# The end of a decoder kernel: last expert item by halves, rows put back by one fp32 product, tile 0 normalized on TensorE

## The edit

In the last expert item, the products of the left half (bank 6) come first and raise `e_side`; ScalarE waits for that with its left half, and for the whole item with its right one. It scales each half into a plain fp32 tile `y_slot`, and then copies the norm's bias into the bank just read. `scatter` is one fp32 product where it was two fp32r ones. For tile 0 the last pass is no longer VectorE's: ScalarE makes a diagonal matrix `by_root` of the reciprocal roots, TensorE multiplies the centered rows by it on top of the bias in banks 6 and 7, and ScalarE copies the sums to `h`. VectorE takes each tile's reciprocal within the tile's centering. The dummy products that keep TensorE busy (`keep_warm`) stand behind the scatters now and are three instead of five.

```diff
@@ -292,11 +292,11 @@
         eactTl = room(3072, 2, 4, P, of=arena_r)
         act = room(4096, 2, 512)
         esilu = room(5120, 2, 512)
-        yh = room(6144, D, of=arena_r)
-        yl = [room(at, 512, of=arena_r) for at in (4096 + 512, 5120 + 512)]
+        y_slot = room(6144, D)
         pick = room(7168, NT, P)
         put = room(7424, NT, P)
-        putT = room(7680, NT, P, of=arena_r)
+        putT = room(7680, NT, P)
+        by_root = pick[:, 0, :]
         zeros = room(12288, 512)
         xg = h[:, 0, :]
         ysb = h[:, 1, :]
...
@@ -612,7 +618,10 @@
                     store_rows(last)
                 expert_item(last, k, NE - 1)
             for n in range(4):
-                sp.wait_ge(h_ready, 12 + n + 1)
+                if n < 2:
+                    sp.wait_ge(out_copied, n + 1)
+                else:
+                    sp.wait_ge(h_ready, 12 + n - 1)
                 tt, cols = n // 2, slice(512 * (n % 2), 512 * (n % 2) + 512)
                 sp.dma_start(out[0, tt * P:tt * P + P, cols], h[:, tt, cols]).then_inc(done, 16)
             sp.wait_ge(done, 16 * 4)
...
@@ -951,15 +960,13 @@
                     act_e.activation(std[:, tt, 0:1], std[:, tt, 1:2], ACT.Sqrt).then_inc(std_ready, 1)
 
                 root(0)
-                if k < 3:
-                    turn_h(first, 0)
+                turn_h(first, 0)
                 root(1)
-                if k < 3:
-                    move_low(first, k)
-                    if k:
-                        split_weights((AT["q_b"], N_FIRST)[k - 1] + 2)
-                    turn_h(first, 1)
-                    load_norm(k + 1)
+                move_low(first, k)
+                if k:
+                    split_weights((AT["q_b"], N_FIRST)[k - 1] + 2)
+                turn_h(first, 1)
+                load_norm(k + 1)
 
             attention(JOBS_A, 0, 0, job_a, AT["out_a"], 0, False, along_a)
             split_weights(AT["out_a"] + 5)
...
@@ -1031,13 +1038,20 @@
                                              bank[4 + f % 2][:, :].rearrange("p (c n) -> p c n", c=4), ACT.Copy)\
                                  .then_inc(e_high, 1)
                         elif what == "y":
-                            expert_used(act_e, i, PER_EXPERT - 1)
                             if last:
                                 act_e.wait_ge(e_putT_moved, 1)
+                                act_e.wait_ge(ln_landed, 32 * 4)
+                                act_e.wait_ge(e_side, 1)
                                 for half in range(2):
-                                    act_e.activation(yh[:, 512 * half:512 * half + 512], bank[6 + half][:, :], ACT.Copy,
-                                                     scale=gate_slot[:, 0:1]).then_inc(e_y_high, 1)
+                                    cols = slice(512 * half, 512 * half + 512)
+                                    if half:
+                                        expert_used(act_e, i, PER_EXPERT - 1)
+                                    act_e.activation(y_slot[:, cols], bank[6 + half][:, :], ACT.Copy,
+                                                     scale=gate_slot[:, 0:1]).then_inc(e_y_scaled, 1)
+                                    act_e.wait_ge(e_y_scaled, half + 1)
+                                    act_e.activation(bank[6 + half][:, :], lnp[:, 1, cols], ACT.Copy).then_inc(biased, 1)
                             else:
+                                expert_used(act_e, i, PER_EXPERT - 1)
                                 act_e.wait_ge(y_stored, 16 * i + 1)
                                 act_e.activation(ysb[:, 0:512], bank[6][:, :], ACT.Copy).then_inc(e_y, 1)
                         elif what == "base" and last:
...
@@ -1056,7 +1070,23 @@
             with act_e.Fori(0, last) as i:
                 expert_step(i)
             expert_step(last, last=True)
-            norm_part(3, None)
+
+            def last_root(tt):
+
+                act_e.wait_ge(var_ready, NT * 3 + tt + 1)
+                act_e.activation(std[:, tt, 0:1], std[:, tt, 1:2], ACT.Sqrt).then_inc(std_ready, 1)
+
+            def copy_out(half):
+
+                act_e.wait_ge(out_summed, half + 1)
+                act_e.activation(h[:, 0, 512 * half:512 * half + 512], bank[6 + half][:, :], ACT.Copy).then_inc(out_copied, 1)
+
+            last_root(0)
+            act_e.wait_ge(rooted, 1)
+            act_e.activation(by_root, ident[:, :], ACT.Copy, scale=std[:, 0, 1:2]).then_inc(root_turned, 1)
+            copy_out(0)
+            last_root(1)
+            copy_out(1)
 
 
         @block.tensor
...
@@ -1540,13 +1570,19 @@
 
                 if n == 0:
                     pe.wait_ge(e_putT_moved, 1)
-                if n < 2:
-                    pe.wait_ge(e_y_low, n + 1)
+                tt, half = n // 2, n % 2
+                pe.wait_ge(e_y_scaled, half + 1)
                 pe.wait_ge(preloaded, 8 + n + 1)
-                tt, half = n // 2, n % 2
-                back = bank[BACK_BANK[n]][:, :]
-                pe.matmul(back, putT[:, tt, :], yh[:, 512 * half:512 * half + 512], start=False, stop=False, skip_group_check=True)
-                pe.matmul(back, putT[:, tt, :], yl[half], start=False, stop=True, skip_group_check=True).then_inc(e_back, 1)
+                pe.matmul(bank[BACK_BANK[n]][:, :], putT[:, tt, :], y_slot[:, 512 * half:512 * half + 512], start=False, stop=True,
+                          skip_group_check=True).then_inc(e_back, 1)
+
+            def scaled_rows(half):
+
+                pe.wait_ge(biased, half + 1)
+                pe.wait_ge(root_turned, 1)
+                pe.wait_ge(centered, half + 1)
+                pe.matmul(bank[6 + half][:, :], by_root, pre[:, 0, 512 * half:512 * half + 512], start=False, stop=True,
+                          skip_group_check=True).then_inc(out_summed, 1)
 
             def expert_step(i, last=False):
 
...
@@ -1561,12 +1597,14 @@
                     pe.wait_ge(split, n + 1 + PER_EXPERT * i)
                     if kind == "o":
                         wts = both(n, 2)
-                        for j in range(2):
-                            for side in range(2):
-                                ins = product(bank[6 + side][:, :],
-                                              [t[:, f % 2, 2 * half + j, :] for t in (eactTh, eactTl)],
-                                              [t[:, j, 512 * side:512 * side + 512] for t in wts],
-                                              (f == 0 and half == 0 and j == 0), (f == FT - 1 and half == 1 and j == 1))
+                        closing = last and k == PER_EXPERT - 1
+                        for j, side in [(0, 0), (1, 0), (0, 1), (1, 1)] if closing else [(0, 0), (0, 1), (1, 0), (1, 1)]:
+                            ins = product(bank[6 + side][:, :],
+                                          [t[:, f % 2, 2 * half + j, :] for t in (eactTh, eactTl)],
+                                          [t[:, j, 512 * side:512 * side + 512] for t in wts],
+                                          (f == 0 and half == 0 and j == 0), (f == FT - 1 and half == 1 and j == 1))
+                            if closing and (j, side) == (1, 0):
+                                ins.then_inc(e_side, 1)
                     else:
                         wts = both(n, 4)
                         for c in range(4):
...
@@ -1603,9 +1641,11 @@
             with pe.Fori(0, last) as i:
                 expert_step(i)
             expert_step(last, last=True)
-            keep_warm(4, 5)
             for n in range(4):
                 scatter(n)
+            keep_warm(4, 3)
+            for half in range(2):
+                scaled_rows(half)
 
 
         @block.vector
...
@@ -2072,13 +2112,7 @@
                             dve.wait_ge(e_high, i * FT + f + 1)
                             dve.tensor_tensor(eactTl[:, f % 2, :, :], bank[4 + f % 2][:, :].rearrange("p (c n) -> p c n", c=4),
                                               eactTh[:, f % 2, :, :].bitcast(F32), ALU.subtract).then_inc(e_low, 1)
-                        elif what == "y" and last:
-                            for half in range(2):
-                                dve.wait_ge(e_y_high, half + 1)
-                                dve.scalar_tensor_tensor(out=yl[half], in0=bank[6 + half][:, :], scalar=gate_slot[:, 0:1],
-                                                         in1=yh[:, 512 * half:512 * half + 512].bitcast(F32),
-                                                         op0=ALU.mult, op1=ALU.subtract).then_inc(e_y_low, 1)
-                        elif what == "y":
+                        elif what == "y" and not last:
                             expert_used(dve, i, PER_EXPERT - 1)
                             dve.wait_ge(y_stored, 16 * i + 1)
                             dve.tensor_copy(ysb[:, 512:1024], bank[7][:, :]).then_inc(e_y, 1)
...
@@ -2138,9 +2172,23 @@
                 for half in range(2):
                     dve.wait_ge(e_back, 2 * tt + half + 1)
```

(30 more changed lines are left out.)

## The program it belongs to

```python
ALPHA = (2 * DEPTH) ** 0.25
LN_EPS = 1e-5

def layer_norm(x, g, b):
    xf = x.astype(jnp.float32)
    mu = xf.mean(-1, keepdims=True)
    var = jnp.square(xf - mu).mean(-1, keepdims=True)
    return ((xf - mu) * lax.rsqrt(var + LN_EPS) * g + b).astype(x.dtype)

# moe_swiglu, in blocks of 128 rows sorted by expert
def expert_block(args):
    xblk, e = args
    g, u = jnp.split(xblk @ w_in[e], 2, axis=-1)
    return (jax.nn.silu(g) * u) @ w_out[e]
...
yb = (yb.astype(jnp.float32) * buf_w[:, None]).astype(h.dtype)
out = jnp.zeros((n_tok, d), h.dtype).at[buf_tok].add(yb)

# the layer, l = 1
ffn = moe_swiglu(h, moe_router[l // 2], moe_w_in[l // 2], moe_w_out[l // 2])
h = layer_norm(ALPHA * h + ffn, ln_g[l, 1], ln_b[l, 1])
```

## Where the time went without the edit

| | before |
|---|---|
| median of 3 runs | 1438.48 us |
| profiled execution, its own time | 1439.69 us |
| span of its profile | 1438.0 us |
| TensorE matmul busy | 1409.2 us, 98% |
| VectorE busy | 1158.1 us, 81% |
| ScalarE busy | 963.5 us, 67% |
| mean granted TensorE clock | 0.995 |
| chain that ended last | PE 93%, DVE 4%, ACT 2%, issue 1% |

### Profiler output for the unedited kernel

The page is one execution under the profiler, slowest core; times in us unless marked ns, Lnnn a source line. Parts: engine busy times, 40 slices in busy tenths (PEclk is TensorE's granted clock), DMA queues, the critical chain, the costliest instruction groups (busy, mean ns, idle before and its releaser), DMA issues.

```text
span 1438.0 us, 19640 instructions
## 1 busy us (share of the span) xinstructions
PE 1409.2 (98%) x7200; PEld 1176.4 (82%) x7200; DVE 1158.1 (81%) x1008; ACT 963.5 (67%) x901; POOL 81.3 (6%) x101
## 2 busy tenths in 40 slices
PE   8999999999989999999999999999999999999997
PEld 6877899998867788888888888888888888888885
DVE  5879555554667888898898888889889888889997
ACT  5656354433455677877877787787777778777774
POOL 2033100000031200000000000000000000000020
PEclk9999999999999999999999999999999999999999
DMA  9851269756605999999999999999999999999990
GB/s 317 214 157 60 88 208 356 270 176 192 189 30 183 335 396 395 387 394 378 366 397 375 370 390 380 374 380 394 372 369 396 370 366 397 380 377 381 396 345 30
DMA packets 206929, 443.18 MB, mean 308 GB/s; under 512 B 10752, under 2 KB 42528, under 8 KB 206880
## 3 DMA queue, kind: packets, MB, share of 16 engines
q1 hardware_dynamic: 200192, 425.22, 81.7%
q10 hardware_dynamic: 5536, 13.11, 2.5%
q0 software_dynamic: 1152, 4.19, 0.7%
HBM read 426.76 MB, written 15.73 MB: 308 GB/s over the span
## 4 chain that ended last, share of the span: by engine, by line
PE 93%; DVE 4%; ACT 2%; issue 1%; DMA 0%; DVEq 0%; SPq 0%; ACTq 0%
PE bank L1074 29%; PE bank L1076 28%; PE bank L1075 28%; PE bank L1584 2%; PE bank L1341 2%; PE bank L1091 1%; ACT arena L915 1%; PE bank L1308 1%; DMA ring<-in_w_in_a_dram 0%; PE bank L1535 0%; DVE wl L2127 0%; PE bank L1388 0%; DVE wl L1628 0%; PE bank L1526 0%; ACT wh L741 0%
## 5 line engine op out<-in xcount | busy, mean ns | idle before, releaser
L1074 PE MATMUL bank<-wh,arena_r 128*128 128x512 f32 x1432 | 564.0, 394 | 0.1
L2127 DVE TENSOR_TENSOR wl<-ring,wh 128x2048 fp32r<-128x2048 f32 x221 | 504.8, 2292 | 68.5 <-ACT wh L1005 67.8
L1076 PE MATMUL bank<-wl,arena_r 128*128 128x512 f32 x1432 | 558.0, 390 | 0.0
L1075 PE MATMUL bank<-wh,arena_r 128*128 128x512 f32 x1432 | 557.3, 389 | 0.0
L1005 ACT ACTIVATE wh<-ring 128x2048 fp32r<-128x2048 f32 x221 | 423.5, 1919 | 92.3 <-PE bank L1076 92.2
L1074 PEld LDWEIGHTS bank<-wh,arena_r 128*128 128x128 f32 x1432 | 268.9, 188 | 57.3 <-DVE wl L2127 3.5
L1076 PEld LDWEIGHTS bank<-wl,arena_r 128*128 128x128 f32 x1432 | 268.8, 188 | 56.9
L1075 PEld LDWEIGHTS bank<-wh,arena_r 128*128 128x128 f32 x1432 | 269.1, 188 | 53.9
L1628 DVE TENSOR_TENSOR wl<-ring,wh 128x2048 fp32r<-128x2048 f32 (+1 forms) x60 | 135.5, 2262 | 88.2 <-ACT wh L741 88.0
L741 ACT ACTIVATE wh<-ring 128x2048 fp32r<-128x2048 f32 (+1 forms) x63 | 119.2, 1894 | 102.9 <-PE bank L1076 99.3
L2127 DVE TENSOR_TENSOR wl<-arena,wh 128x2048 fp32r<-128x2048 f32 x64 | 146.5, 2292 | 19.9 <-ACT wh L1005 19.8
(11 more groups left out here) (281 smaller groups left out, 1212.3 us busy)
## 6 DMA issues: line engine op xcount, KB each, us to landing
ring<-in_moe_w_in_dram SPq DMA_DIRECT2D x168, 1024.0 KB
ring<-in_moe_w_out_dram SPq DMA_DIRECT2D x56, 1024.0 KB
arena<-in_moe_w_out_dram SPq DMA_DIRECT2D x40, 1024.0 KB, 8.9
slot<-in_moe_w_in_dram SPq DMA_DIRECT2D x32, 1024.0 KB, 8.5
arena<-in_moe_w_in_dram SPq DMA_DIRECT2D x24, 1024.0 KB, 7.3
ring<-in_dense_w_in_dram SPq DMA_DIRECT2D x22, 1024.0 KB
slot<-in_moe_w_out_dram SPq DMA_DIRECT2D x16, 1024.0 KB, 7.3
ring<-in_dense_w_out_dram SPq DMA_DIRECT2D x11, 1024.0 KB
```

Source lines behind the costliest of these rows:

```text
L1074: pe.matmul(out_, lh, rh, start=start, stop=False, skip_group_check=True)
L1075: pe.matmul(out_, ll, rh, start=False, stop=False, skip_group_check=True)
L1076: return pe.matmul(out_, lh, rl, start=False, stop=stop, skip_group_check=True)
L2127: dve.tensor_tensor(wl[:, n % SPLITS, :], slot_at[SLOT[k % PER_EXPERT]], wh[:, n % SPLITS, :].bitcast(F32), ALU.subtract).then_inc(split, 1)
```

## Timing with the edit

Run time stayed within half a per cent, down by 0.13%.

| | before | after |
|---|---|---|
| median | 1438.87 us, 20 runs (1436.76 to 1440.86) | 1436.92 us, 20 runs (1434.48 to 1438.71) |
| ratio | | 0.9987, 95% interval 0.9981 to 0.9993 |
| span of the profile | 1438.0 us | 1434.2 us |
| last expert product ends | 1424.02 | 1422.76 |
| from there to the end of the span | 13.98 us | 11.44 us |

The kernel became 1.95 us faster, 0.13%; the interval is 1.0 to 2.7 us. The profiled spans differ by 3.8 us, but 1.26 of that lies ahead of the end of the last expert product, where only the order of the last item's products was changed. So the changed part is read from the end of the last expert product, and there it is 13.98 - 11.44 = 2.54 us. Spans are given to 0.1 us, and differences between two of them are no finer than that.

The account below looks back on a forecast made before the run. The prediction took VectorE's tail behind the last expert product to set the end; hand-over -1.2, last pass -1.5, reciprocal +0.2 and stores -0.15 summed to -2.65 us, so 1435.8 us, between 1434.9 and 1436.9 in 8 cases of 10.

Parts of the forecast that it names:

- The hand-over from TensorE to VectorE: Behind the last expert product: left half scaled early, remainders gone, second statistics end near 1426.55, 1.2 us gained on the path.
- the put-back product: TensorE's fp32 product putting a half's rows back before the statistics: 512 columns take about 0.95 us.
- Tile 0's last pass: At the kernel's end: tile 0's last pass with its reciprocal leaves VectorE, removing 1.52 us.
- the reciprocal between the centering passes: On VectorE at the kernel's end: one reciprocal comes back between two centering passes, costing 0.15 to 0.2 us.
- The diagonal, the products and the copies out: On TensorE and ScalarE from about 1428 to 1431, under VectorE's statistics and centering of tile 1, ending about 1431.4.
- The stores: After the last pass: 256 KB each, 2.1 us to landing as before; the last may queue 0 to 0.3 us less.
- The sum: Over the kernel's end: -1.2 - 1.5 + 0.2 - 0.15 = -2.65 us, so 1435.8 us.
- The rival: Kernel's end: wide fp32 products near 2 us each, ScalarE's chain behind, tile 0 stored last, about 1439; chance of slower 0.03.

## Looking back

### Why the direction and the mechanism were right and the number too low

The main cause of the measured 1.95 us is a tail that is 2.54 us shorter: from the end of the last expert product to the end of the profiled span it was 13.98 us before and is 11.44 after. The median span over all executions fell by 2.45 us (1437.3 to 1434.85). The gain has two parts: VectorE starts earlier behind TensorE, and it has one pass less to do.

1. **The hand-over from TensorE to VectorE.** The prediction had the second statistics 1.2 us earlier, with the left half scaled under the right half's products and the put-back product at 0.95 us. Right in mechanism: they end 2.65 us behind the last expert product instead of 3.70, 1.05 less, and the fp32 products took 0.96 each. The small error, 0.12 us, is mostly in the products: the end of the second was put 1.83 us behind the last expert product, less than two of its own 0.95, and measured 1.92. ScalarE's scaling is not on the chain. With the left half taken up only at the end of the item the second statistics end 3.87 us behind the last product, later than the 3.70 before the change, and the device time was 1437.92 us, 1.00 above the changed kernel's. So the gain is the overlap; what the missing remainders would bring without the bias copies (0.60 us each in ScalarE's queue) is not shown. The dummy products that once stood ahead of the put-back products ended 0.52 us before these could start, so their move gained nothing. With the put-back products in fp32r, which drops the remainder of the rows, the tail is 10.83 us: their fp32 form keeps 0.6 us on the path. The Trainium skill, page "FP8 and Floating Point Precision", section "TensorE Precision Notes", gives true FP32 four passes through the array; the chain agrees, 0.96 us a product against 0.23 for an fp32r one of the same size.

2. **Tile 0's last pass.** The prediction took 1.52 us off VectorE and put 0.15 to 0.2 back for the reciprocal between the centering passes, 1.3 in all. Right: with this pass put back on VectorE, and the diagonal route gone, the tail is 12.89 us, so the pass was worth 1.45 (1.40 by the end of VectorE's last pass). The device time of that kernel was 1437.17 us, only 0.25 above the changed kernel's, with intervals of over 1 us, so the 1.4 us is shown by the traces and not by the device times. The diagonal, the products and the copies out ran from 1426.60 to 1429.69, while VectorE's chain reached the end of tile 1's centering only at about 1430.2. In that chain the reciprocal cost 0.07 us, not 0.15 to 0.2: it starts at 1426.41, while the pass ahead of it runs until 1426.49.

3. **The stores.** The prediction allowed 0 to 0.3 us for a shorter queue. From the end of VectorE's last pass to the end of the span it took 2.52 us before and 2.45 after. That is no more than the rounding of the spans, so nothing was gained there.

4. **The sum.** Predicted for the tail: -2.65 us. Measured to the end of VectorE's last pass: -1.05 (hand-over) - 1.42 (from the end of the second statistics to the end of the last pass, 7.76 us before and 6.34 after) = -2.47; to the end of the span, -2.54. This step held. The rival, products of 2 us and a tile 0 that is stored last, did not come: tile 0's stores are issued first.

5. **From the tail to the device time.** Here the prediction failed: 1435.8 us (1434.9 to 1436.9) against 1436.92. It took the whole gain of the tail off the device time, so a change of the time outside the span stood at nothing in it, and it took it off a median of only three runs. Device time minus span rose from 1.75 to 2.08 us, a cost of 0.33 that no row of the trace shows. The kernel before measured 1438.87 in 20 runs, 0.39 above the 1438.48 of those three. The tail itself came out 0.11 short of the forecast. Then 1438.87 - 2.54 + 0.33 = 1436.66, and the 0.26 that is left is well inside the interval of 1.0 to 2.7 us on the gain. Either of the two larger terms alone would have left the result inside the range (1438.48 - 2.65 + 0.33 = 1436.16, 1438.87 - 2.65 = 1436.22).

What brings the 0.33 us is not settled. It is in all three kernels that keep the diagonal route (the changed one, the one with the left half taken up late, the one with fp32r products) and not in the one with the pass back. Two more fp32 products on TensorE left the difference at 1.73, six more small ScalarE copies made it 1.86, and 18 of them 1.76, so neither more products on TensorE nor a price for each ScalarE instruction explains it. The stores' waits on ScalarE's copies, the bias copies and the new waits between the engines were not taken apart.

### What to carry to other kernels

Where a long product ends in two banks, let it finish one bank first, so that the next engine drains it while the other is filled; undoing that alone here cost 1.26 us of tail, more than the whole gain of the hand-over. A pass can leave the engine that sets the end even if it takes three longer steps elsewhere (diagonal, product, copy), if that engine has other work for the time they need; look on the chain afterwards whether they are there. Count what such a route costs outside the trace, too: here it took 1.45 us off the tail and put 0.33 us on the time outside the span. For a change of a few microseconds in a long kernel, compare the stretch behind a common landmark, and take the device time from many runs of both.

### What the runs showed of the hardware beyond that

**The end of the last expert product moves by 2.3 us, and two dips of TensorE's clock go with it.** It ended between 1421.91 and 1424.20 in eight kernels that are the same up to the last expert item. The granted clock of two stretches differs between them, shown for the kernel before and for the one with the last pass back on VectorE (window, its us, PE busy and records, granted clock, DMA share, GB/s). Before:

```profile
10.00:15.00 5.00, 3.96 (x11) 0.67 1.09 334
...
12.00:13.00 1.00, 1.00 (x4) 0.50 1.05 375
...
425.00:430.00 5.00, 5.00 (x18) 0.69 0.00 0
```

With the pass back:

```profile
10.00:15.00 5.00, 3.67 (x16) 1.00 1.05 301
425.00:430.00 5.00, 5.00 (x27) 1.00 0.00 0
```

Between 12 and 15 us the kernel before ran wholly at 0.50 of the clock, 1.2 GHz, after TensorE had stood nearly still from 9 to 11 waiting for VectorE's remainder of a weight item; with the pass back it stood still from 10 to 11 and stayed at 2.4 GHz. In the four profiles with this dip TensorE had waited 1.9 to 2.0 us for that remainder, in the four without it 1.2 to 1.7. The changed kernel's profile had only the second dip (0.68).

The first score reduction on VectorE parts the two stretches. It started at 78.67 to 79.14 us in the four profiles with the first dip and at 77.51 to 78.34 in the four without; of the 1.26 us by which the profiled body of the changed kernel was shorter, 1.11 was there already (77.76 against 78.87), far from the change. From there to the end of the last expert product it was 1345.00 to 1345.20 us in the five profiles with the second dip and 1344.39 to 1344.49 in the three without, so that one goes with about 0.6 us. The dips don't explain everything: the kernel with two more TensorE products had no first dip and still reached the score reduction at 78.34. The Trainium skill, page "TensorE: Matmul & The Clock Gate", section "What's actually happening", names the same two levels and calls the warm-up at the start of a kernel run-variable; these traces, of kernels with the same start, vary in the first dip too.

**Time outside the span isn't constant.** It was 1.75 us for two of the kernels, 1.73, 1.76 and 1.86 for three others and 2.08 for three more, each steady within 0.12 us over its runs.
